# The front and the scan of a hybrid decoder layer joined into one program, with projection, kernel products and modulation rows spread between the scan units

## What was changed

The two programs become one without a barrier between them; a clearing of semaphores with a barrier now stands behind the scan. All eight tables stay in the chip's memory (EE), so the writes to and reads from scr_tab are gone. Ahead of the first scan unit TensorE makes only quarter 0 of the projection and two of the eight KC products; quarters 1 to 3, six products and all eight adaLN row pieces stand between `la` and `y` in TensorE's order. The row pieces share one weight buffer (wad[1]), each load waiting for the piece before, and wGM's two halves go to the same queue between them. ScalarE makes all 32 evictions of hT where VectorE made 16; GpSimd zeroes the buffers that VectorE zeroed, and VectorE makes the last LC group, which GpSimd made. Reciprocals and square roots are taken for four tiles at once. C comes in with two long-row loads in place of four short-row ones and is transposed differently, and x tiles 4 to 7 are asked for only once three modulation pieces are done.

```diff
 class Kern:
...
-    def clear_sems(self):
-
-        self.nc.clear_and_free_semaphores(self.used)
+    def clear_sems(self, first):
+        self.nc.clear_and_free_semaphores(self.used[first:])
         self.nc.all_engine_barrier()
-        self.used = []
+        self.used = self.used[:first]
...
-def stage_front(nc, K):
...
-                for qq in range(1, 4):
-                    for ti in range(2):
-                        e.wait_ge(s_ts, 2 * qq + ti + 1)
-                        e.dma_start(out=K.scr_tab[:, ti, qq * 4:(qq + 1) * 4, :], in_=EB[qq][ti][:].rearrange("p (a c) -> p a c", c=256)).then_inc(s_to[ti], 16)
-                e.wait_ge(s_to[0], 48)
-                e.wait_ge(s_to[1], 48)
...
-                turn(0)
-                states_turn()
-                la_kc(2)
-                la_kc(3)
-                row(0)
-                turn(1)
-                proj(0)
-                row(1)
-                la_kc(4)
-                la_kc(5)
-                turn(2)
-                proj(1)
-                row(2)
-                la_kc(6)
-                la_kc(7)
-                turn(3)
-                proj(2)
-                row(3)
-                turn_sample()
-                proj(3)
-                proj(4)
-                e.wait_ge(s_ua, 17)
...
-                def evict(b, quarter, group):
-                    if b == 3:
-                        e.wait_ge(s_lcd, 4)
-                    for k in range(1, 8, 2):
-                        if k > 1:
-                            quarter(group, k // 2 - 1)
-                        g = 8 * b + k
-                        e.wait_ge(s_tr, g + 1)
-                        e.tensor_scalar(hT[:, k, b * 512:(b + 1) * 512], pb[g % 3], modT[:, 8 + k, 0:1], modT[:, k, 0:1], ALU.mult, ALU.add).then_inc(s_evd, 1)
...
-def stage_s5(nc, K):
...
-                la(1)
-                la(2)
-                mod(4)
-                y(0, range(3))
-                la(3)
-                past(0)
-                y(0, range(3, 8))
-                mod(5)
-                la(4)
-                fin_rows(0)
-                past(1)
-                y(1, range(3))
-                la(5)
-                y(1, range(3, 8))
-                mod(6)
-                la(6)
-                fin_rows(1)
-                past(2)
-                y(2, range(3))
-                la(7)
...
+KC_ORDER = [6, 7, 0, 1, 2, 3, 4, 5]
...
+def stage_s5(nc, K):
...
+    EE = at(nc, "E", [128, 4, 2, 1024], F32, E_AT)
...
+            def load_row(j):
+                if j:
+                    e.wait_ge(s_b7, B7_AT["row%d" % (j - 1)])
+                else:
+                    e.wait_ge(s_mps, 4)
+                c0 = 2048 + j * 512
+                e.dma_start(out=wad[1][:], in_=cw(K.wada[:, c0:c0 + 512])).then_inc(s_rw, 16)
+                if j == 0:
+                    e.wait_ge(s_tr, 34)
+                if j >= 2:
+                    e.wait_ge(s_mrow, j - 1)
+                e.dma_start(out=bada[j % 2], in_=K.bada.rearrange("(o n) -> o n", o=1)[:, c0:c0 + 512].to_broadcast([17, 512])).then_inc(s_ba[j % 2], 16)
...
+            load_row(0)
+            for j in range(8):
+                if j < 7:
+                    load_row(j + 1)
+                if j == 4:
+                    e.wait_ge(s_tfree, 4)
+                    e.dma_start(out=wGM[:, :, 512:1024], in_=cw(K.win[:, 1024:1536])).then_inc(K.s_wGM, 16)
+                if j == 5:
+                    e.dma_start(out=wGM[:, :, 0:512], in_=cw(K.win[:, 512:1024])).then_inc(K.s_wGM, 16)
...
+            def proj(q, b):
+                t0, tn = TBS[b]
+                if q == 0:
+                    if b < 4:
+                        e.wait_ge(s_eva, 8 * b + 8)
+                    else:
+                        e.wait_ge(s_smp, 4)
+                n = u_count(q, b)
+                if n == 1:
+                    e.wait_ge(s_wU, 16)
+                    e.wait_ge(s_CT, 7)
+                else:
+                    e.wait_ge(s_ua, n - 1)
+                for k in range(8):
+                    ins = e.matmul(pb[6][:, 0:tn], wU[:, k, q * 128:(q + 1) * 128], hT[:, k, t0:t0 + tn], start=(k == 0), stop=(k == 7))
+                ins.then_inc(s_ups, 1)
+
...
+            def row(j):
+                b7_begins("row%d" % j)
+                e.wait_ge(s_rw, 16 * (j + 1))
+                for k in range(8):
+                    ins = e.matmul(pb[7][64:81, :], cT[:, k, :], wad[1][:, k, :], start=(k == 0), stop=(k == 7), tile_position=(0, 64))
+                ins.then_inc(s_b7, 1)
...
+            turn(0)
+            states_turn()
+            la_turn(0)
+            la_turn(1)
+            kc(0)
+            turn(1)
+            proj(0, 0)
+            kc(1)
+            la_turn(2)
+            la_turn(3)
+            turn(2)
+            proj(0, 1)
+            la_turn(4)
+            la_turn(5)
+            turn(3)
+            turn_sample()
+            proj(0, 2)
+            la_turn(6)
+            proj(0, 3)
+            la_turn(7)
+            proj(0, 4)
+            la(0)
+            kc(2)
+            proj(1, 0)
+            kc(3)
+            proj(1, 1)
+            la(1)
+            kc(4)
+            proj(1, 2)
+            kc(5)
+            row(0)
+            proj(1, 3)
+            proj(1, 4)
+            la(2)
+            kc(6)
+            kc(7)
+            proj(2, 0)
+            y(0, 0)
+            y(0, 1)
+            past(0)
+            y(0, 2)
+            la(3)
+            row(1)
+            for j in range(3, 7):
+                proj(2, j - 2)
+                y(0, j)
+            y(0, 7)
+            la(4)
+            fin_rows(0)
+            past(1)
+            proj(3, 0)
+            for j in range(3):
+                y(1, j)
+            la(5)
+            row(2)
+            past(2)
+            for j in range(3, 7):
+                proj(3, j - 2)
+                y(1, j)
+            row(3)
+            y(1, 7)
+            la(6)
+            fin_rows(1)
+            past(3)
+            row(4)
+            for j in range(3):
+                y(2, j)
+            la(7)
+            row(5)
+            for j in range(3, 8):
+                y(2, j)
+            fin_rows(2)
+            row(6)
+            for j in range(6):
+                y_inner(3, j)
+            row(7)
+            for j in range(6):
+                y_outer(3, j)
+            for j in range(6, 8):
+                y_inner(3, j)
+                y_outer(3, j)
+            fin_rows(3)
...
+            def block_evict(b):
+                for k in range(8):
+                    evict(b, k)
+                    if b < 3 and k % 2:
+                        square(4 * (b + 1) + k // 2)
+                    if b == 2 and k == 7:
+                        square(16)
+                if b < 3:
+                    root(b + 1, 4)
+                if b == 2:
+                    root(4, 1)
...
+            wp_group(0)
+            lc_group(0)
+            modulation()
+            diag(0, 4)
+            wp_group(1)
+            lc_group(1)
+            diag(1, 4)
+            kc(0)
+            wp_group(2)
+            lc_group(2)
+            kc(1)
+            diag(2, 4)
+            wp_group(3)
+            lc_group(3)
+            diag(3, 4)
+            states()
+            factors()
+            table_angle(0)
+            diag(4, 1)
+            sample()
+            table_angle(1)
+            table_angle(2)
+            table_angle(3)
+
+            def sample_states(q):
...
+            KCS = {0: (2, 3), 1: (4, 5), 2: (6, 7)}
+            for u in range(8):
...
+                for c in KCS.get(u, ())[:1]:
+                    kc(c)
+                for ri in range(2):
+                    e.wait_ge(s_v, m1 if ri else m0)
+                    for par in range(2):
+                        cs_ = slice(par * 256, (par + 1) * 256)
+                        r8 = small[:, 0, 2 * u + par:2 * u + par + 1].to_broadcast([128, 256])
+                        g = done(e.tensor_tensor_scan(G[:, ri, cs_], r8, M[:, ri, cs_], 0.0, ALU.mult, ALU.add))
+                for c in KCS.get(u, ())[1:2]:
+                    kc(c)
...
@@ def build_program():
-                stage_front(nc, K)
-                K.clear_sems()
...
-                stage_s5(nc, K)
+        kept = len(K.used)
+        stage_s5(nc, K)
+        K.clear_sems(kept)
...
```

More of the change, by code:

```diff
@@ L1177, with tau_place, kc_bank, kc_done @@
 PRE_AT = CONST_AT + 4672
+U_AT = FIVE_AT
+LA_AT = U_AT + 17408
+LC_AT = LA_AT + 16384
+KC_AT = LC_AT + 16384
+SM_AT = KC_AT + 8192
+CP_AT = 142016
+E_AT = 146368
+HS_AT = E_AT + 32768
+ROWS_AT = HS_AT + 8704
+WU_AT = ROWS_AT + 8192
+WAD_AT = WU_AT + 8192
+PAIR_AT = WAD_AT + 8192
+PROW_AT = PAIR_AT + 16384
+KC_ORDER = [6, 7, 0, 1, 2, 3, 4, 5]
+def tau_place(c):
+    return 3 - c // 2, c % 2
+def kc_bank(n):
+    return 3 if n < 2 else 4 + n % 2
+def kc_done(n):
+    return n if n <= 2 else n + 4
@@ L2200, in build_program @@
         K.x1d = scratch("x1_scratch", [T, D])
```

(49 more changed lines are left out.)

1718 lines of the change are left out of this document (770 added, 948 removed).

## The computation

```python
def decoder_layer(x, c, h0_re, h0_im, conv_past, p):
    mod = jax.nn.silu(c) @ p['w_ada'] + p['b_ada']
    shift_m, scale_m, gate_m, shift_f, scale_f, gate_f = jnp.split(mod[:, None, :], 6, axis=-1)
    h = rms_norm(x, p['norm1_g']) * (1 + scale_m) + shift_m
    z = h @ p['w_in']
    s5_u, gm_u, gm_v, g_a, g_b = ...
    y5, h_re, h_im = s5_scan(s5_u, h0_re, h0_im, ...)
    ...

def s5_scan(u, h0_re, h0_im, a_re, a_im, log_dt, b_re, b_im, c_re, c_im, d_skip):
    ...
    a_bar = jnp.exp(lam * dt)
    b_bar = ((a_bar - 1.0) / lam)[..., None] * lax.complex(b_re, b_im)
    bu = jnp.einsum('gph,ntgh->ntgp', b_bar, uf)
    _, h = lax.associative_scan(combine, (a_seq, bu), axis=1)
    y = jnp.real(jnp.einsum('ghp,ntgp->ntgh', c_mat, h)) + d_skip * uf
```

## The kernel as it stood

| | us |
|---|---|
| median of 3 runs | 1144.25 (1144.21 to 1144.31) |
| the profiled execution's own time | 1141.76 |
| span in its trace, slowest core | 1140.2 |
| PE busy (all of the span) | 1029.6 (90%) |
| DVE busy | 763.6 (67%) |
| ACT busy | 496.2 (44%) |
| POOL busy | 310.6 (27%) |

### One profiled run, no edit

How to read it: one execution, slowest core, us unless ns; L and a number is a source line. 1 busy time by engine, 2 the same in 40 slices (tenths; PEclk the granted TensorE clock), 3 DMA queues, 4 the chain that set the end, 5 groups by cost and what they waited for, 6 DMA issues and landing times. The chain is left out here.

```text
span 1140.2 us, 18876 instructions; the slowest of 8 cores (1131.6 to 1140.2 us)
## 1 busy us (share of the span) xinstructions
PE 1029.6 (90%) x6447; PEld 551.7 (48%) x6544; DVE 763.6 (67%) x1220; ACT 496.2 (44%) x729; POOL 310.6 (27%) x279
## 2 busy tenths in 40 slices
PE   1478966897999999999999899999999999998996
PEld 1476733445655554444444444444444555554443
DVE  5867859994566655555599777777225999997222
ACT  2624552564344444544455544444113555553111
POOL 4131102214200110110200255554224444442222
PEclk9979996678999999999999999999999999999999
DMA  9957327946800160573399599985224455530232
GB/s 136 225 128 149 63 112 145 192 85 71 109 2 2 18 75 20 77 134 73 115 270 262 134 138 129 134 113 74 74 111 127 63 71 79 77 45 13 93 111 93
DMA packets 132971, 118.13 MB, mean 104 GB/s; under 512 B 35556, under 2 KB 117252, under 8 KB 132844
## 3 DMA queue, kind: packets, MB, share of 16 engines
q0 software_dynamic: 102576, 52.47, 37.4%
q1 hardware_dynamic: 30300, 64.44, 17.8%
HBM read 146.24 MB, written 22.56 MB: 148 GB/s over the span
## 5 line engine op out<-in xcount | busy, mean ns | idle before, releaser
L1951 PE MATMUL pp<-hT,gy_region 128*128 128x512 bf16 (+1 forms) x1342 | 298.8, 378 | 5.4 <-PEq L1653 1.4
L1951 PEld LDWEIGHTS pp<-hT,gy_region 128*128 128x128 bf16 x1376 | 132.5, 97 | 163.3 <-issue 4.9
L1963 PE MATMUL pp<-wdn,aT 128*128 128x512 bf16 x733 | 161.2, 379 | 0.8
L1862 POOL TENSOR_TENSOR aT<-Cg,Cv 128x1024 bf16<-128x1024 f32 (+1 forms) x44 | 103.4, 2351 | 159.1 <-DVE Cv L2060 97.0
L1963 PEld LDWEIGHTS pp<-wdn,aT 128*128 128x128 bf16 x748 | 73.2, 98 | 88.1 <-issue 0.3
L1987 ACT ACTIVATE Cv<-pp,bcv,wc 128x1024 f32<-128x1024 f32 (+1 forms) x44 | 52.9, 1202 | 62.9 <-PE pp L1951 62.9
L2014 ACT ACTIVATE junk<-x1t 128x1024 bf16<-128x1024 f32 x17 | 18.0, 1056 | 139.9 <-POOL x1t L1874 139.9
L1874 POOL TENSOR_TENSOR x1t<-x1t,yt 128x512 f32<-128x512 f32 x34 | 43.1, 1266 | 124.8 <-DVE yt L2103 124.8
L1987 ACT ACTIVATE Cg<-pp,bcv,wc 128x1024 f32<-128x1024 f32 (+1 forms) x44 | 52.9, 1202 | 54.0 <-PE pp L1951 54.0
L1591 DVE SCALAR_TENSOR_TENSOR tB<-tB,tZ 128x512 f32<-128x512 f32 (+1 forms) x40 | 24.4, 611 | 71.0 <-ACT tZ L1477 71.0
L1409 PE MATMUL pp<-hT,wga 128*128 128x512 bf16 (+1 forms) x315 | 64.8, 347 | 0.3
(11 more groups left out here) (344 smaller groups left out, 1893.3 us busy)
## 6 DMA issues: line engine op xcount, KB each, us to landing
gy_region<-w_up POOLq DMA_DIRECT2D x44, 512.0 KB, 8.8
xt<-x SPq DMA_DIRECT2D x17, 512.0 KB, 11.7
x1t<-x_scratch SPq DMA_DIRECT2D x17, 512.0 KB, 3.3
y<-x1t SPq DMA_DIRECT2D x17, 512.0 KB, 2.6
wad<-w_ada POOLq DMA_DIRECT2D x8, 1024.0 KB, 13.4
wdn<-w_down POOLq DMA_DIRECT2D x8, 704.0 KB, 9.6
xtB<-x SPq DMA_DIRECT2D x9, 512.0 KB, 8.8
x_scratch<-xtB SPq DMA_DIRECT2D x9, 512.0 KB, 11.8
```

The source lines that it names most:

```text
L1862: e.tensor_tensor(aT[:, i, 0:m], Cg[n % 2][:, 0:m], Cv[n % 2][:, 0:m], ALU.mult).then_inc(s_at, 1)
L1951: ins = e.matmul(ps[:, c0:c0 + n_], W[:, k, half, :], h2T[:, k, t0 + c0:t0 + c0 + n_], start=(k == 0), stop=(k == 7))
L1963: ins = e.matmul(ps[:, h * 512:(h + 1) * 512], aT[:, kc, loc:loc + 128], wdn[:, kc, h * 512:(h + 1) * 512], start=(kc == 0), stop=(kc == 21))
```

## Measured

Slower: a run takes 2.1% more time than it did.

The changed kernel takes 1168.11 us (1165.47 to 1173.79) against 1144.28 us of the kernel before beside it: a ratio of 1.0211, with a 95% interval of 1.0167 to 1.0254. It is 24 us slower. The profiled execution took 1170.19 us, the slowest core's span is 1168.6 us.

What follows compares the result with a forecast made beforehand. Bound by order rather than one engine, with scan and tail at VectorE's pace of about 10.2 us a unit; 34 us gained in front less 22 given back leaves 12 off 1144.25, so 1132 us, range 1114 to 1149.

Steps and rivals of the forecast that it cites:

- The front gets shorter: Ahead of the first scan unit: TensorE loses 43.5 us of work, so the unit starts at 137 us, 34 us earlier.
- The moved work in the scan: In the scan: the 43.5 us moved there return, about half hidden in TensorE's waits; 22 us given back in all.
- the crowded stretches of TensorE's order: Between two `la` with four projection blocks and five outputs: near 18 us against a unit's 10.2, about 17 us given back.
- VectorE's KC products and the barrier: In and behind the scan: VectorE's six KC products and the barrier add about 5 us.
- The chain of row pieces: One weight buffer, 13.4 us a load: standstill of 30 us or more gives about 1152 us; slower had 0.19 overall.
- What the mix stage and all behind it do: Stages behind the scan: unchanged, starting 12 us earlier, so 12 us come off the end.

## Review

### Why the prediction was wrong

The kernel was forecast at 1132 us, 12 us faster, in a range of 1114 to 1149 us. It took 1168.11 us, 24 us more than before.

**Main cause.** It is a chain of waits, and leaving its loads out takes away the whole loss. The adaLN row pieces (eight groups of eight matmuls, each with 1 MB of weights of its own) share one weight buffer, so each load starts only when the piece before is done. The last six of them stand close together in TensorE's order, and TensorE stops at the next piece with all scan work behind it. In the trace pieces 2 to 7 come 12.4 to 16.1 us apart, the last four wait 23.0 us in sum for their weights, and the last stands before the final outputs of the scan. With seven of the eight loads left out and nothing else changed, the mix stage (the first behind the scan) starts at 267.87 us and not at 295.72, and four of seven executions took 1142.5 to 1146.2 us (the others 1155.6 to 1158.9) where the changed kernel took 1167.1 to 1171.2 on the same chip. With all loads kept, the pieces spread evenly over the scan and the two gMLP loads one piece later, the kernel took 1152.8 us, 0.65% more than before and not 2.3%. With about 19 us of TensorE's projection work taken out, the time fell by only 4 to 7 us, and the pieces still took 71.6 us from the third to the last, against 70.4.

**The front gets shorter: right, somewhat too large.** The first scan unit (a group of channels that VectorE scans; there are eight) was expected at 137 us and comes at 143.78, from 170.84 before: 27.1 us earlier and not 34. A part of the miss, 3 us, is there by 57 us. The groups of TensorE from 20 to 60 us show the new transposes of C, 128 small matmuls that stand ahead of the modulation matmuls, and the latter's wait for weights, whose later loads go out only after the first of these matmuls:

```profile
L401 PE MATMUL pp<-ident,E 16*64 16x16 f32 x64 | 6.6, 263 | 0.0
L401 PE MATMUL pp<-ident,hT 16*64 16x16 f32 x64 | 6.6, 263 | 0.0
...
L390 PE MATMUL pp<-cT,wad 128*128 128x17 bf16 x128 | 3.9, 176 | 17.1 <-DMA wad<-w_ada 17.1
```

VectorE takes up the modulation result only afterwards, at 56.93 us, where it took it up at 53.94 before:

```profile
56.93 0.44 DVE L873 TENSOR_TENSOR modT<-pp,bg 128x272 f32<-128x272 f32 x1 [6.44 <-PE pp L390]
```

```profile
53.94 0.43 DVE L555 TENSOR_TENSOR modT<-pp,bg 128x272 f32<-128x272 f32 x1
```

No run tested this, and where the other 4 us of the miss arise stays open.

**The moved work in the scan: 22 us were to be given back, and it was 25.** The forecast had 17 us for the crowded stretches of TensorE's order (the moved projections, products and pieces, half of them hidden in waits) and 5 us for VectorE's KC products and the barrier. It took 10.2 us a unit as the pace before, which is the first step alone; the seven steps took 10.2 to 12.5 us, 77.3 in sum. The run without the loads shows these terms without the chain. From unit 0 to unit 7 it takes 98.7 us, 21.4 more than before: 3.9 in the first two steps, which hold four of the KC products, 4.2 in the third, and 13.3 in the later ones. Unit 7 to mix costs 3.8 us more. The third step has a wait that the prediction didn't see: in the changed kernel TensorE stands 4.06 us for the last KC product from VectorE, ahead of the first outputs and the states of unit 3 (the fourth), and with the projections thinned out it waited 8.72 us, and unit 3 came at 184.78 us, hardly earlier than the 185.27. 27.1 less these 25.2 leaves 1.9 us, and this is where the mix stage stands in that run (267.87 us, at 269.73 before). Thus even without the chain there was next to nothing of the 12 us; the front's miss of 7 us and 3 more in the scan took the rest.

**The chain of row pieces was named as the strongest way to the other side and left out of the sum.** This is the step that failed and turned the sign. It was said that five loads at 13.4 us stand where TensorE has some 45 us of plain work, and that a standstill of 30 us or more would give about 1152 us. The 45 us were read well: without the loads it is 45.8 us from the start of piece 2 to the start of piece 7. With them it is 70.4, five cycles of 12.4 to 16.1 us. The waits for weights are 23.0 us, the mix stage moves by 27.9, and the time was 1168 us, so the price was too low as well. The rest of the 27.9 is mostly the clock: in the stretch from 230 to 260 us the mean granted clock is 0.72 of full speed, and 0.94 without the loads. The matmuls of pieces 5, 6 and 7, which follow waits of 7.13, 4.42 and 5.75 us, ran wholly or in most part at the lower of the two levels, 1.2 GHz, and took 1.3 to 1.7 us longer each than without the loads, 4.6 in sum (3.57 us for the eight of piece 6, against 1.89). The Trainium skill, page "TensorE: Matmul & The Clock Gate", Part 1, gives the array's clock an idle state of 1.2 GHz and a busy one of 2.4 GHz; by that, the trace agrees, here with 3.57 against 1.89 us. The arithmetic was at hand. Five loads at 13.4 us are 67 us, 22 more than the 45, and the difference should have been a term, not a condition; with it the sum would have ended at 1154 us, slower than before.

**One buffer and the place of the pieces are one cause.** The chain needs both. Loads were idle while they could have run: the load of piece 1 goes out at 159.60 us and its piece is made at 185.09, and the next loads go out at 189.13 and 213.46 us, the first two of them here:

```profile
159.60 0.89 POOL L337 DMA_DIRECT2D wad<-w_ada  x1 [31.22 <-PE pp L511]
...
189.13 0.92 POOL L337 DMA_DIRECT2D wad<-w_ada  x1 [25.67 <-PE pp L511]
```

Then the rest is crowded. The Trainium skill says on its page "DMA: Bandwidth & Descriptors", in "Rules for kernel authors", that to overlap a transfer with compute it is to be issued early and its semaphore waited on late. By that, the trace agrees: with the pieces spread evenly the waits fell from 19.7 to 25.5 us on the eight cores to 2.1 to 10.8, and 16 to 19 us of the time came back. A second weight buffer wasn't tried. It would have been there where the waits are: the projection's weights lie in a buffer of the same size (wad[0], named wU), and its last reader comes right before piece 3:

```profile
222.95 0.62 PE L490 MATMUL pp<-hT,wad 128*128 128x128 bf16 x8
```

Whether it would do as much as the spread order stays open.

**What the mix stage and all behind it do: right.** They were expected to be unchanged, and from the mix stage's first matmul to the end of the span it is 872.9 us, against 870.5 before.

### What to carry to other kernels

When work with its own loads is dealt out between steps of another chain, lay its buffer cycle (load plus use) beside the places it is given, from the first to the last: n uses of one buffer need n - 1 full cycles, here 12 to 16 us each, however little computing stands between. If the last places are nearer than a cycle, an engine that works in order stands still with everything behind it. Ask the same of a product handed from another engine: here TensorE waited for VectorE's last KC product with the states of the next unit behind it, and thinning TensorE's own work only made that wait longer. And a rival that can be computed from rows belongs in the sum before it is called unlikely.

### What the runs showed of the hardware that was not expected

After a wait of 4.42 us the eight 512-column matmuls of piece 6 took 3.57 us instead of 1.89, so the wait cost 6.1. A long wait isn't needed for that: piece 4 took 3.57 us after a wait of 5.72 us in the changed kernel, and also without the loads, where its wait was 0.79 us.

In one place less work on TensorE went with a lower clock. With the loads of seven row pieces left out, all eight cores made piece 2 in 1.90 us. With seven eighths of three projection quarters left out as well, four of the eight cores made it at the lower level, in 3.58 us, and their mix stage began at 263.1 to 266.4 us, against 253.0 to 256.5 on the other four.

What the two gMLP loads in the same queue cost the chain isn't shown: on the slowest core the two steps between pieces beside them were 16.1 and 15.0 us and the others 12.4 to 13.6, but on four of the eight cores the first of the two was 12.5 to 13.2 us.
